# First products after a norm: latent stream first, and unit by unit from a middle chunk on

## What was changed

In `abreast` with 512 columns, the first chunk's high products are done for the latent columns of all three units, as soon as a new semaphore tells that the latent `u_hi` is there, and then for the context columns. The first five chunks (four with 256 columns) are still multiplied for the three units side by side; the others are multiplied for the first unit to its end, then the second, then the third, and each unit is counted as used at its own end. In `natural` the first chunk's latent tiles wait for the new semaphore alone, the context tiles for the old one. ScalarE raises the new semaphore; nothing else in its order, or in VectorE's, is touched.

```diff
+                side_by_side = 5 if nt == ALL else 4
+                if nt == ALL:
+                    pe.wait_ge(s_ufirst, n_norm + 1)
+                    for s in streams(nt):
+                        if s:
+                            pe.wait_ge(s_uhi, at + 1)
+                        for g in range(AHEAD):
+                            pe.matmul(bank[g][:, span(s)], w_hi[:, g, 0, :], u_hi[:, 0, span(s)], start=(s == 0),
+                                      stop=False, skip_group_check=True)
+                            pe.matmul(bank[g][:, span(s)], w_lo[:, g, 0, :], u_hi[:, 0, span(s)], start=False,
+                                      stop=False, skip_group_check=True)
-                for k in range(ND):
+                for k in range(side_by_side):
                     pe.wait_ge(s_uhi, at + k + 1)
                     for g in range(AHEAD):
+                        if k == 0 and nt == ALL:
+                            continue
                         ...
                     pe.wait_ge(s_ulo, at + k + 1)
                     for g in range(AHEAD):
+                        pe.matmul(bank[g][:, 0:nt], w_hi[:, g, k, :], u_lo[:, k, 0:nt], start=False, stop=False,
+                                  skip_group_check=True)
+                for g in range(AHEAD):
+                    for k in range(side_by_side, ND):
+                        pe.wait_ge(s_ulo, at + k + 1)
+                        pe.matmul(bank[g][:, 0:nt], w_hi[:, g, k, :], u_hi[:, k, 0:nt], start=False, stop=False,
+                                  skip_group_check=True)
+                        pe.matmul(bank[g][:, 0:nt], w_lo[:, g, k, :], u_hi[:, k, 0:nt], start=False, stop=False,
+                                  skip_group_check=True)
                         mm = pe.matmul(bank[g][:, 0:nt], w_hi[:, g, k, :], u_lo[:, k, 0:nt], start=False,
-                                       stop=(k == ND - 1))
-                        if k == ND - 1:
-                            mm.then_inc(s_used, 1)
+                                       stop=(k == ND - 1), skip_group_check=True)
+                    mm.then_inc(s_used, 1)
@@ natural @@
-                    if u_wait is not None:
+                    if u_wait is not None and k:
                         pe.wait_ge(s_uhi, u_wait + k + 1)
                     for t in range(ntile):
+                        if u_wait is not None and k == 0 and t == 0:
+                            pe.wait_ge(s_ufirst, n_norm + 1)
+                        if u_wait is not None and k == 0 and t == 2:
+                            pe.wait_ge(s_uhi, u_wait + 1)
@@ ScalarE, norm @@
                         ins = act.activation(u_hi[:, d, span(s)], norm_t[:, d % 4, span(s)], ACT.Identity,
                                              bias=shift_c[:, s, d:d + 1])
+                        if d == 0 and s == 0 and nt == ALL:
+                            ins.then_inc(s_ufirst, 1)
                     ins.then_inc(s_uhi, 1)
```

More of the change, by code:

```diff
@@ L216, in program @@
         s_nt = sem("normed")
+        s_ufirst = sem("first_latent_u_hi_ready")
         s_uhi = sem("u_hi_ready")
@@ L395, in abreast @@
+                for k in range(side_by_side):
                     pe.wait_ge(s_uhi, at + k + 1)
                     for g in range(AHEAD):
-                        pe.matmul(bank[g][:, 0:nt], w_hi[:, g, k, :], u_hi[:, k, 0:nt], start=(k == 0), stop=False)
-                        pe.matmul(bank[g][:, 0:nt], w_lo[:, g, k, :], u_hi[:, k, 0:nt], start=False, stop=False)
+                        if k == 0 and nt == ALL:
+                            continue
+                        pe.matmul(bank[g][:, 0:nt], w_hi[:, g, k, :], u_hi[:, k, 0:nt], start=(k == 0), stop=False,
+                                  skip_group_check=True)
+                        pe.matmul(bank[g][:, 0:nt], w_lo[:, g, k, :], u_hi[:, k, 0:nt], start=False, stop=False,
+                                  skip_group_check=True)
@@ L505, in head_spread, with natural @@
                 pe.matmul(bank[6][:, 0:nt], ones[:], head_t[:, 0, 0:nt], start=True, stop=True).then_inc(s_hbc, 1)
-            def natural(banks, unit, j, ntile, half_of=(0, 2), u_wait=None, bank_wait=None):
+            def natural(banks, unit, j, ntile, half_of=(0, 2), u_wait=None, n_norm=None, bank_wait=None):
                 slot = unit % RING
@@ L542, in mixer @@
                 for j in range(4):
-                    natural(range(4), unit + j, j, 4, u_wait=u_count(n_norm))
+                    natural(range(4), unit + j, j, 4, u_wait=u_count(n_norm), n_norm=n_norm)
                 unit += 4
```

## What the kernel has to compute

```python
def ffn_half(h, mod, k0, norm_w, wg, wu, wd):
    u = modulate(rmsnorm(h, norm_w), mod[:, k0, None], mod[:, k0 + 1, None])
    y = (jax.nn.silu(u @ wg) * (u @ wu)) @ wd          # 1024 -> 2816 -> 1024
    return h + 0.5 * mod[:, k0 + 2, None] * y

for l in range(DEPTH):                                  # DEPTH = 2
    h = ffn_half(h, mod_lat, 0, ...); hc = ffn_half(hc, mod_ctx, 0, ...)
    uc = modulate(rmsnorm(hc, norm_w[l, 1]), ...)
    y_c, s_f, s_b = mixer(uc, *mix_args, zeros_state, zeros_state, False, not last)
    u = modulate(rmsnorm(h, norm_w[l, 1]), ...)
    y, _, _ = mixer(u, *mix_args, s_f, s_b, True, True) # starts with u @ w_in
    h = h + mod_lat[:, 5, None] * y
    h = ffn_half(h, mod_lat, 6, ...)
    if not last:
        hc = hc + mod_ctx[:, 5, None] * y_c
        hc = ffn_half(hc, mod_ctx, 6, ...)
return rmsnorm(h, final_norm_w)
```

## Baseline

| | |
|---|---|
| time, median of 3 runs | 1987.65 us (1984.37 to 1988.5) |
| profiled execution, its own time | 1990.52 us |
| its span | 1988.9 us |
| TensorE busy (PE) | 1952.4 us, 98% |
| VectorE busy (DVE) | 1262.4 us, 63% |
| ScalarE busy (ACT) | 794.7 us, 40% |
| granted TensorE clock, mean | 0.992 |
| share of PE in the chain that ended last | 93% |
| TensorE waiting for `w_lo` before L332 | 4.5 us in 4 waits, the longest 3.0 |
| TensorE waiting for `u_hi` before L397 | 3.9 us in 1 wait |

### One profiled run, no edit

How to read it: one execution, slowest core, us unless ns; L and a number is a source line. 1 busy time by engine, 2 the same in 40 slices (tenths; PEclk the granted TensorE clock), 3 DMA queues, 4 the chain that set the end, 5 groups by cost and what they waited for, 6 DMA issues and landing times.

```text
span 1988.9 us, 28983 instructions
## 1 busy us (share of the span) xinstructions
PE 1952.4 (98%) x10006; PEld 1654.5 (83%) x10006; DVE 1262.4 (63%) x2048; ACT 794.7 (40%) x1083; POOL 72.3 (4%) x142
## 2 busy tenths in 40 slices
PE   8999999999999999999999999999999998999998
PEld 3788888888888888888888888888888897899998
DVE  2657566676666466667576675756758687475555
ACT  2432222355654323532222354232225576456444
POOL 0000000000000000000000000000000000000000
PEclk8999999999999999999999999999999999999999
DMA  7246444433223243345445424544544333445564
GB/s 309 96 140 207 138 159 169 159 106 117 65 74 111 86 141 122 106 139 199 137 159 176 159 94 158 174 148 143 195 138 133 100 106 118 159 142 180 181 184 153
DMA packets 78664, 287.39 MB, mean 144 GB/s; under 512 B 8768, under 2 KB 10048, under 8 KB 77824
## 3 DMA queue, kind: packets, MB, share of 16 engines
q1 hardware_dynamic: 58912, 212.89, 32.4%
q0 software_dynamic: 19392, 73.34, 11.2%
q10 hardware_dynamic: 288, 0.18, 0.0%
HBM read 285.34 MB, written 1.05 MB: 144 GB/s over the span
## 4 chain that ended last, share of the span: by engine, by line
PE 93%; DMA 3%; DVE 2%; ACT 1%; issue 1%; SPq 0%; DVEq 0%; ACTq 0%
PE bank L332 26%; PE bank L334 26%; PE bank L333 26%; DMA raw<-weights 2%; PE bank L472 2%; PE bank L661 2%; PE bank L522 1%; PE bank L528 1%; PE bank L523 1%; PE bank L397 1%; PE bank L398 1%; PE bank L401 1%; ACT w_hi L684 1%; PE bank L360 1%; PE bank L605 1%
## 5 line engine op out<-in xcount | busy, mean ns | idle before, releaser
L332 PE MATMUL bank<-u_hi,w_hi 128*128 128x512 f32 (+1 forms) x1824 | 664.9, 365 | 3.5 <-DVE w_lo L950 3.4
L333 PE MATMUL bank<-u_lo,w_hi 128*128 128x512 f32 (+1 forms) x1824 | 655.2, 359 | 0.0
L334 PE MATMUL bank<-u_hi,w_lo 128*128 128x512 f32 (+1 forms) x1824 | 655.2, 359 | 0.0
L950 DVE TENSOR_TENSOR w_lo<-raw,w_hi 128x1024 fp32r<-128x1024 f32 x384 | 469.0, 1222 | 248.4 <-ACT w_hi L684 219.3
L684 ACT ACTIVATE w_hi<-raw 128x1024 fp32r<-128x1024 f32 x384 | 404.7, 1055 | 438.2 <-DMA raw<-weights 435.6
L332 PEld LDWEIGHTS bank<-u_hi,w_hi 128*128 128x128 f32 x1824 | 345.0, 189 | 55.6 <-DVE w_lo L950 4.9
L334 PEld LDWEIGHTS bank<-u_hi,w_lo 128*128 128x128 f32 x1824 | 344.7, 189 | 51.1
L333 PEld LDWEIGHTS bank<-u_lo,w_hi 128*128 128x128 f32 x1824 | 345.1, 189 | 50.6 <-issue 0.7
L332 PE MATMUL bank<-hid_hi,w_hi 128*128 128x512 f32 (+1 forms) x832 | 299.0, 359 | 1.4 <-DVE w_lo L950 1.1
L334 PE MATMUL bank<-hid_hi,w_lo 128*128 128x512 f32 (+1 forms) x832 | 298.3, 358 | 0.0
L333 PE MATMUL bank<-hid_lo,w_hi 128*128 128x512 f32 (+1 forms) x832 | 298.2, 358 | 0.0
(11 more groups left out here) (152 smaller groups left out, 1505.0 us busy)
## 6 DMA issues: line engine op xcount, KB each, us to landing
raw<-weights SPq DMA_DIRECT2D x384, 512.0 KB, 3.5
ada_raw<-adaw POOLq DMA_DIRECT2D x128, 512.0 KB, 4.2
start_w<-weights SPq DMA_DIRECT2D x8, 1024.0 KB, 12.3
box<-box POOLq DMA_DIRECT2D x4, 1024.0 KB, 8.2
h<-resid SPq DMA_DIRECT2D x1, 2048.0 KB, 19.4
silu_c<-c POOLq DMA_DIRECT2D x1, 1024.0 KB, 5.0
out<-sig_a SPq DMA_DIRECT2D x8, 128.0 KB, 2.0
poolw<-poolw POOLq DMA_DIRECT2D x2, 256.0 KB, 10.9
```

Source lines behind the costliest of these rows:

```text
L332: pe.matmul(ps, w_hi[:, slot, k, :], hi(k), start=first, stop=False)
L333: pe.matmul(ps, w_hi[:, slot, k, :], lo(k), start=False, stop=False)
L334: mm = pe.matmul(ps, w_lo[:, slot, k, :], hi(k), start=False, stop=last)
L950: dve.tensor_tensor(view(w_lo, (j % RING) * UNIT, [1, UNIT]), raw[:, j % RING, :], view(w_hi, (j % RING) * UNIT, [1, UNIT]).bitcast(F32), ...
```

## Measured

New time over old: 0.9956, so close to no change.

The changed kernel took 1976.6 us (median of 5 runs, 1975.97 to 1980.3) where the kernel before took 1986.14 us (5 runs, 1984.37 to 1988.5): a ratio of 0.9956, 95% interval 0.9939 to 0.9973, 8.7 us at the ratio. The forecast was 1982.4, with 1979.5 as its low end; it was reckoned from the median of the first three runs, 1987.65.

The account below looks back on a forecast made before the run. TensorE, busy for 98% of the span, was taken as the bound; gains of 2.45 + 1.9 + 1.1 = 5.4 us gave 1982.2. Predicted 1982.4 us, range 1979.5 to 1986.0.

Parts of the forecast that it names:

- The wait at the last half: Last feed-forward half, 256 tokens: 3.1 us lost before, slot 0 free 2.9 us earlier, 2.45 us gained behind the SiLU's table load.
- waiting for chunks of `u`: VectorE makes the last chunk's `u_lo` only just before the first unit needs it, which may cost some tenths.
- The wait at the wide halves: At the three wide halves a stall of about 0.6 us each goes entirely: 1.9 us gained.
- The earlier start: After the norms: 0.15 us at two halves, 0.25 at two mixers, 0.3 at the very first half; 1.1 us.
- The narrow products: At the start of a half, twelve half-width matmuls at 0.12 replace six at 0.23, costing back 0.1 us.
- The sum: Gains of 2.45 at the last half, 1.9 at the wide halves and 1.1 at the starts: 5.4 us.
- the clock: Strongest way to slower: narrow products leave gaps, clock falls to 1.2 GHz at five starts, 12.5 us lost, 1994.8; slower 0.06.

## Looking back

### Why the prediction was half right

Main cause: the changed kernel is faster because TensorE waits less after each norm. In a fit of time against mean granted clock it is 6.0 +- 0.3 us faster than the kernel before at equal clock (17 runs against 70), and the forecast had 5.4 us for exactly these waits. Added up from the traces, stage by stage, they come to 4.2 to 5.3 us: 0.6 at the first norm and half, 1.3 to 1.4 at the four norms that follow, 0.4 at each of the next two wide halves, 1.5 to 2.5 at the last half. So 0.7 to 1.8 us of the 6.0 have no stage; the mean clock also counts half clock that falls where TensorE has no product, as after the last one, and the fit cannot tell that apart. The measured gain is larger, 9.5 us in the first medians and 9.2 in the means of all runs, because the changed kernel also ran at a higher mean clock, 0.9950 against 0.9935, worth 3.1 us by the fit. The forecast put that at nothing: it had no term for half clock in the kernel before that the changed one might lack. This is the step that failed, and with it the range, whose low end of 1979.5 lay over the measured 1976.6.

**The wait at the last half.** Forecast: 3.1 us lost before; slot 0 of the weight ring comes free 2.9 us earlier, but ScalarE splits the new weights only behind the SiLU, whose table load of 1.28 us lets only 2.45 of it through. The traces show 3.2 us lost before and 0.65 after, 2.6 gained, with the SiLU starting at the very end of the table load. The size was right and the table load does what was forecast, but it is not the only bound: the reload of the slot starts 8.8 us after the first product with `u` before and 6.6 and 6.4 us after it in two traces of the changed kernel, 2.2 to 2.4 us earlier and not 2.9. So the reload landed within 0.15 us of the moment at which ScalarE was ready: at 1781.33, with the split starting at 1781.46, in one trace, and in the other at 1785.88, with the split held for it until 1785.90. The Trainium skill, "ScalarE: Activation LUTs", section "What ACT_TABLE_LOAD costs", puts such a load at about 1283 ns whatever the set; the trace's 1.28 us agrees. Some of the gain went again: with only the late chunks unit by unit the whole half became 2.0 us shorter, in the two traces of the changed kernel 1.5 and 2.5. In the first of these TensorE also lost 0.5 us in sum waiting for chunks of `u` around the step from three units side by side to one after the other, as the forecast had feared.

**The wait at the wide halves.** Before, TensorE waited for the first reloaded slot of each half with 512 columns. Forecast 0.6 us each; measured 0.4 to 0.5, and the wait is gone. The mechanism was right, the size a little off: in the kernel before the chain gives the first product after the wait 0.50 us to its end, but the next one started 0.34 us after it, so 0.35 us of wait and 0.11 of slow start were lost.

**The earlier start.** Forecast 0.25 us at each norm, bounded by the products that keep TensorE busy until `u` comes, less 0.1 for narrow ones at a half. The second to fifth norms became 0.3 us shorter each (21.3 to 20.0 us for the four), and the gap after the keep-busy loads is gone. The narrow products cost 0.1 us a half at most.

**The sum.** With only the late chunks unit by unit the kernel was 3.9 us faster at equal clock, with only the first chunk taken stream by stream, latent columns first, 2.6; together they make 6.5, and both in one kernel gave 6.0. The forecast had 4.35 and 1.1. For the first chunk by itself the traces show 1.3 us at the four norms and little elsewhere, near the forecast; the rest of the 2.6 is part of what the fit cannot place.

**What was left out: the clock.** The forecast read the clock only as a risk, that narrow products would make it fall at five starts and give 1994.8 us. No trace shows a fall, that is a stretch at half clock, from 62 to 1560 us, of the changed kernel or of any other. What the forecast did not ask was how much of the kernel before's own time was fallen clock, and whether that is the same in every run. The trace showed it: half clock for 17.1 us at the first norm, and three stretches of 3.4 us late in the kernel, of which the one at 1572 made that part about 1.6 us longer than in a trace without it. A second trace of the same kernel had 10.2 us at the first norm and no fall in the second mixer, and a span of 1980.5 instead of 1988.9 us. Runs of the kernel before spread from 1979.8 to 1996.8 us. The Trainium skill, "TensorE: Matmul & The Clock Gate", section "What's actually happening", states that the low clock is the default which activity lifts, and that what watches the activity runs freely and does not reset when a kernel starts, so the moment of the change varies by 500 ns either way. The traces agree that it varies, but by more: the clock rose at 50.8 us in one execution of the changed kernel and at 56.3 in another.

**What stays open.** Why the falls became rarer. 35 of 70 runs of the kernel before had a mean clock of 0.993 or less, 1 of 17 of the changed one. Chance alone would not give that. But when only 5 products were added to the first half of the kernel before, with its pauses kept except one of 0.5 us, 1 run of 12 had so low a clock, and when 13 were added to the changed kernel, 4 of 12. So, as far as 12 runs tell, a small shift in time can do it without removing pauses, and a shift back did not undo it. A pause of TensorE in the second mixer, waiting for VectorE, was 2.0 to 2.8 us in three traces of the kernel before (one with the 5 products) and 1.0 to 1.6 us in three of the changed kernel (one with the 13); no run changed it alone. The 3.1 us are measured as a difference of clock; that they belong to the change, as the 6.0 us do, is not shown.

### What to carry to other kernels

Where several units go side by side so as to follow an operand as it comes, stop doing so as soon as the rest of the operand is (nearly) there: finishing units one after the other returns buffers earlier at no cost in products, and the reload and the split are then hidden, here all but 0.65 us of them at the last half. Before pricing such a gain, follow the chain past the transfer to the engine that prepares the data: here ScalarE, held by a table load of 1.28 us, was ready within 0.15 us of the reload's landing, so an earlier reload alone would have gained next to nothing. And when runs of one kernel spread by more than the effect, list the granted clock of each and compare at equal clock, check the result against the stages of a trace, and widen the range by what the clock alone moves.

### What was not expected of the hardware

A kernel with 98% busy TensorE spread by 17 us over 70 runs (1979.8 to 1996.8), most of it with the mean granted clock (0.990 to 0.996 in these runs, 2.03 us per 0.001). The same pause in the second mixer, 1.8 and 1.9 us long, was followed by half clock at 1572 us in one trace of the kernel before and by full clock in the other. And with 5 extra products of 1.1 us the mean time was not longer but 2.3 us shorter than that of the 23 runs beside it (1986.77 to 1984.49), with the clock at 0.9951; the interval of that ratio still holds no change.
